# Feed-forward output projections: both parts of x in one matmul of 512 columns, with two adds to the residual

## The chip, the core and the metric

The kernel runs on one core of one Trainium2 chip. A core has TensorE (matmuls, PE in the profile; its weight loads are shown as PEld), VectorE (DVE), ScalarE (ACT), GpSimd (POOL) and SyncE (SP), which here issues the transfers. The metric is the time of one execution on the device in microseconds. Lower is better; the median of several runs is given.

## The reference, cut to what matters

Two blocks of a model for 256 positions and 1024 features, all in float32. Five times in them a feed-forward layer is added to the residual:

```python
# first block, once (ffn)
hn = rmsnorm(h, norm_ffn_g[l])
gu = hn @ w_ffn_in[l]
h = h + (jax.nn.silu(gu[..., :FFN_HIDDEN]) * gu[..., FFN_HIDDEN:]) @ w_ffn_out[l]
...
# second block, two layers, twice in each (ffn1_0, ffn2_0, ffn1_1, ffn2_1)
x = x + 0.5 * swiglu(rmsnorm_2(x, ffn1_norm[layer]), ffn1_w_in[layer], ffn1_w_out[layer])
...
x = x + 0.5 * swiglu(rmsnorm_2(x, ffn2_norm[layer]), ffn2_w_in[layer], ffn2_w_out[layer])
```

The hidden width is 2816 = 22 x 128. Between the layers lie the mixers: two branches and a cross attention in the first block, then a sparse attention (its stage's norm is called mix_0) and a differential attention (mix_1).

## The kernel before, in words

The residual lies turned in HT, features on partitions: 8 blocks of 128 features x 256 positions. Each product is made from two parts of each operand, a high part in the matmul type fp32r and the rest, the low part: weights as WH and WL, activations as XF[:, 0] and XF[:, 1] here (XR, XM, XS, XO in other stages). Three products of the four are summed: high x high, high weight x low activation, low weight x high activation. The helper `mm2` issues these three matmuls, each with its own weight load.

Weights come in units. SP loads a unit into one of three buffers RAW, ScalarE copies its high part to WH (line 1150) as soon as TensorE is done with the unit three before it, VectorE subtracts to get WL (line 1735), and that frees RAW for the next transfer. Each engine has its own program, in an order written out by hand; `asked` and `ahead` place the splits in it. Every `wait_ge` waits for a counted event of another engine (or of the same one).

A feed-forward stage has two halves. In the first, 22 units of 48 matmuls make the hidden values, which go into XF. In the second, the output projection, for each of the 8 blocks m of the output, 22 steps k of three matmuls of 256 columns are summed in columns 0 to 255 of one PSUM bank (of three that are taken in turn, kind "main"); the weights of a block are two units of 704 KB. Then VectorE adds the sum, by the factor 1 or 0.5, to block m of HT (`add_block`, line 1791 or 1793) and signals `hrow`. After that ScalarE and VectorE make the high and low part of the block for the next stage (`chunk_hi`, `chunk_lo`, line 1743) and sum its squares (lines 1761, 1749, 1750 for the last folds). The next stage begins with matmuls that use the blocks in their order, the last blocks last, and then sums the squares over partitions by f32 matmuls (`norm_sum`), which wait for the last fold. After the last stage SP stores each block of HT when it is done (line 2513).

Of the kernel before, what the change touches and what calls it, by code (L numbers as in the profile page):

```python
# [194 lines left out]
def program(nc, A, out):  # L195
# [23 lines left out]
    with ctx:  # L219
# [131 lines left out]
        def F(i):  # L351
            if i == 0:
                return F0
            return FA[:, (i - 1) * 2048:i * 2048] if i <= NA else FB[:, (i - 1 - NA) * 2048:(i - NA) * 2048]

        def tiles(ap, t):
            return ap.rearrange("p (k t) -> p k t", t=t)
# [7 lines left out]
        def par(name, i=None):  # L365
            at, n = PCOLS[name]
            return PAR[:, at:at + n] if i is None else PAR[:, at + i:at + i + 1]
# [5 lines left out]
        def half(buf, n):  # L373
            return buf[:, n * 512:n * 512 + 512]

        def two(buf):
            return tiles(buf[:, 0, :], 256), tiles(buf[:, 1, :], 256)
# [85 lines left out]
        def in_bank(key):  # L463
            return banks[BANK[key]][:, :]
# [25 lines left out]
        def tensor(e, counting):  # L490
# [6 lines left out]
            def take(kind, key):  # L497
                i = kinds[kind][turn[kind] % len(kinds[kind])]
                turn[kind] += 1
                for s, k in emptied.pop(i, ()):  # L500
                    q.wait_ge(s, k)
                BANK[key] = i
                return banks[i]

            def empties(key, *events):
                emptied[BANK[key]] = events

            def mm(o, l, r, start=True, stop=True):
                return e.matmul(o, l, r, start=start, stop=stop)  # L509

            def mm2(o, l, r, start, stop):
                mm(o, l[0], r[0], start, False)
                mm(o, l[0], r[1], False, False)
                return mm(o, l[1], r[0], False, stop)

            def at_k(x, k, a, n):
                return x[0][:, k, a:a + n], x[1][:, k, a:a + n]

            def weights(name, n=256, cols=2048):
                u = U[name]  # L520
                _, _, _, whole = UNITS[u]
                if whole:
                    q.wait_ge(raw[u % NRAW], u)
                    return u, tiles(RAW[:, u % NRAW, 0:cols], n)
                q.wait_ge(lo_done, u)
                return u, tuple(tiles(part, n) for part in split_at(u, cols))
# [9 lines left out]
            def unit_T(name, x, x_name, pieces, *events, kind="main", order=in_time):  # L536
                u, w = weights(name)
                b = take(kind, name)
                for m, k in sorted(((m, k) for m in range(2) for k in range(8)), key=lambda mk: order(*mk)):
                    q.wait_ge(parts, (x_name, k * pieces // 8))  # L540
                    t = mm2(b[:, m * 256:m * 256 + 256], at_k(w, k, m * 128, 128), at_k(x, k, 0, 256), k == 0 and m == 0, k == 7 and m == 1)
                t.then_inc(used.tick(u), 1)
                empties(name, *events)
# [44 lines left out]
            def norm_sum(stage):  # L588

                b = take("aux", ("norm", stage))  # L590
                q.wait_ge(small["con"], 0)
                q.wait_ge(acc, (stage, "all"))
                t = mm(b[:, 0:256], ones128, ACC[:, 0:256])
                if stage in WITH_COLS:
                    for j in range(2):
                        t = mm(b[:, 256 + 2 * j:258 + 2 * j], ACC[:, j * 128:j * 128 + 128], ones128[:, 0:2])
                if stage == "ffn1_0":
                    t = mm(b[:, 256:512], ones128, ACC2[:, 0:256])
                t.then_inc(ssq.tick(stage), 1)
                empties(("norm", stage), (rinv, stage))  # L600

            def ffn(stage, w_in, w_out):
                x = two(XN[stage])
                for c in range(11):
                    unit_T((w_in, c), x, stage, 8, (rscaled, (stage, c)), order=in_time if c else in_order_of_x)
                    if c == 0:
                        norm_sum(stage)
                    unit_T((w_in, 11 + c), x, stage, 8, (ffn_mul, (stage, c)))
                av = tiles(XF[:, 0, :], 256), tiles(XF[:, 1, :], 256)
                for m in range(8):  # L610
                    b = take("main", (w_out, "sum", m))
                    for part in range(2):
                        u, w = weights((w_out, 2 * m + part), 128, 1408)
                        for k in range(11):
                            kk = 11 * part + k
                            q.wait_ge(parts, (stage, "act", kk // 2))
                            t = mm2(b[:, 0:256], at_k(w, k, 0, 128), at_k(av, kk, 0, 256), kk == 0, kk == 21)
                        t.then_inc(used.tick(u), 1)
                    empties((w_out, "sum", m), (hrow, (stage, m)))

# [344 lines left out]
            u, w = weights(name, 48, 384)  # L965
            b = take("main", name)
            for j, k in sorted(((j, k) for j in range(2) for k in range(8)), key=lambda jk: in_order_of_x(*jk)):
                q.wait_ge(parts, ("mix_0", k))
                t = mm2(b[:, j * 48:j * 48 + 48], at_k(xT, k, j * 128, 128), at_k(w, k, 0, 48), k == 0 and j == 0, k == 7 and j == 1)
# [124 lines left out]
            for p in range(11):  # L1094
# [18 lines left out]
                if 0 <= p - 3:  # L1113
# [6 lines left out]
                    b = in_bank(("diff", "o", h // 2))  # L1120
# [601 lines left out]
        def vector(e, counting):  # L1722
# [14 lines left out]
            def asked(name, less=0):  # L1737
                ahead(U[name] + NW - less)
# [29 lines left out]
            def scale(key, u, dst, stage):  # L1768

                q.wait_ge(rinv, stage)  # L1770
                q.wait_ge(used, u)
                e.tensor_tensor(tiles(dst, 256), tiles(in_bank(UNITS[u][0])[:, :], 256), r_of(stage), mult).then_inc(rscaled.tick(key), 1)
# [12 lines left out]
            def add_block(stage, k, src, factor, before):  # L1785

                if before:
                    q.wait_ge(hrow, (before, k))
                h = HT[:, k, :]
                if factor == 1.0:  # L1790
                    e.tensor_tensor(h, h, src, add).then_inc(hrow.tick((stage, k)), 1)  # L1791
                else:
                    e.scalar_tensor_tensor(h, src, factor, h, mult, add).then_inc(hrow.tick((stage, k)), 1)
# [21 lines left out]
            def ffn(stage, w_in, w_out, before, after, factor):  # L1815
                asked((w_in, 0))
                if stage == "ffn1_0":
                    q.wait_ge(rstd, "final2")
                    e.tensor_tensor(R1[:, 0:256], R1[:, 0:256], in_bank(("norm", stage))[:, 256:512], mult).then_inc(cols.tick("final"), 1)
                    q.wait_ge(ln_done, "final2")  # L1820
                    e.tensor_tensor(R1[:, 0:256], R1[:, 0:256], RR, add).then_inc(cols.tick("final2"), 1)
                for c in range(11):
                    asked((w_in, c))
                    o, p = half(F(3), c % 4), half(F(4), c % 4)
                    if c >= 4:
                        q.wait_ge(sr_done, (stage, c - 4))
                    scale((stage, c), U[(w_in, c)], o, stage)
                    asked((w_in, 11 + c))
                    if stage == "ffn1_0" and c < 8:
                        q.wait_ge(rstd, "final")  # L1830
                        q.wait_ge(acc, (stage, "all"))
                        e.scalar_tensor_tensor(HT[:, c, :], HT[:, c, :], par("final_g", c), RR, mult, mult).then_inc(hrow.tick(("final", c)), 1)
                    q.wait_ge(used, U[(w_in, 11 + c)])
                    q.wait_ge(sr_done, (stage, c))
                    e.tensor_tensor(p, p, in_bank((w_in, 11 + c))[:, :], mult).then_inc(ffn_mul.tick((stage, c)), 1)  # L1835
                    q.wait_ge(ffn_mul, (stage, c))
                    low_part((stage, "act", c), p, XF, c * 512, 512)
                for m in range(8):
                    asked((w_out, 2 * m))
                    asked((w_out, 2 * m + 1))  # L1840
                    q.wait_ge(used, U[(w_out, 2 * m + 1)])
                    add_block(stage, m, in_bank((w_out, "sum", m))[:, 0:256], factor, before)
                    if after:
                        chunk_lo(after, m)

# [319 lines left out]
            for n in range(4):  # L2165
                asked(("w_br_attn", n))
                for m in range(2):
                    k = 2 * n + m
# [443 lines left out]
```

## Time and profile before

| | |
|---|---|
| time of the runs, median of 3 | 1685.17 us (1684.91 to 1692.47) |
| span of the profiled execution, first to last instruction | 1678.1 us |
| median of the runs less that span | 7.1 us |
| TensorE matmul busy | 1647.0 us, 98%, 14060 matmuls |
| TensorE weight load busy | 1598.3 us, 95% |
| VectorE busy | 1078.4 us, 64% |
| ScalarE busy | 919.8 us, 55% |
| GpSimd busy | 159.3 us, 9% |
| TensorE clock granted, mean | 0.997 |

The profile is of one execution; the profiled execution's own time is not listed apart from its span, so the third line of the table says how far the span lies below the median. Matmuls overlap in the profile (one of 256 columns lasts 280 ns, and the next starts some 117 ns after it), so the pace is read from starts and counts, not from the durations. Line 509 is the helper that issues a matmul, so matmuls are told apart by their tiles: `bank<-XF,WH` is one of an output projection with high weights.

### The profile page before, as it was taken

How to read it: one execution, taken by the hardware profiler on the slowest of the kernel's cores; microseconds unless marked ns; L12 is line 12 of the kernel's file. 1: busy time of each engine (PE TensorE's matmuls, PEld its weight loads, DVE VectorE, ACT ScalarE, POOL GpSimd, SP SyncE). 2: the span in 40 equal slices, each digit the busy share in tenths (PEclk: the TensorE clock that was granted, in tenths of full speed). 3: DMA queues.
4: the chain of work that ended last, by engine and by line, in shares of the span. 5: the costliest groups of instructions: out<-in, count | busy, mean ns of one | idle time of the engine just before them, and what ended most of it. 6: DMA issues, size and time to landing. Idle time of an engine off the chain costs nothing.

```text
span 1678.1 us, 32155 instructions
## 1 busy us (share of the span) xinstructions
PE 1647.0 (98%) x14060; PEld 1598.3 (95%) x14060; DVE 1078.4 (64%) x1331; ACT 919.8 (55%) x1248; POOL 159.3 (9%) x63
## 2 busy tenths in 40 slices
PE   7999999999999999999999899999999999999999
PEld 7999989999999999999998699999999998799999
DVE  6888868674665567765578856655655557665553
ACT  6966778445444455444487844444443447754432
POOL 0000000000022101220000002210122000012210
PEclk9999999999999999999999999999999999999999
DMA  7554443544355465545542235546554564245544
GB/s 267 185 178 161 142 151 128 199 176 151 129 200 185 157 206 203 185 162 183 199 148 101 102 127 199 178 156 200 202 198 162 173 222 149 103 147 187 186 156 129
DMA packets 44636, 284.12 MB, mean 169 GB/s; under 512 B 4944, under 2 KB 6608, under 8 KB 17744
## 3 DMA queue, kind: packets, MB, share of 16 engines
q1 hardware_dynamic: 44352, 281.99, 48.9%
q8 instruction: 111, 1.82, 0.4%
q14 instruction: 29, 0.24, 0.0%
q10 hardware_dynamic: 144, 0.08, 0.0%
HBM read 281.00 MB, written 1.05 MB: 168 GB/s over the span
## 4 chain that ended last, share of the span: by engine, by line
PE 84%; DVE 7%; ACT 6%; issue 2%; DMA 1%; DVEq 0%; ACTq 0%
PE bank L509 83%; ACT WH L1150 2%; DVE WL L1735 2%; PE bank L658 1%; ACT SB L1273 1%; DVE HT L1791 1%; DVE STAT L1878 0%; ACT XR L1157 0%; DVE XM L1743 0%; ACT FB L1174 0%; ACT XM L1157 0%; DVE FB L1761 0%; DMA RAW<-in_nsa_w_out 0%; DMA PAR<-in_par 0%; DVE SB L1875 0%
## 5 line engine op out<-in xcount | busy, mean ns | idle before, releaser
L1735 DVE TENSOR_TENSOR WL<-RAW,WH 128x2048 fp32r<-128x2048 f32 (+1 forms) x282 | 590.6, 2096 | 288.7 <-ACT WH L1150 288.1
L509 PE MATMUL bank<-XR,WH 128*128 128x256 f32 x3648 | 649.1, 281 | 11.2 <-DVE WL L1920 10.6
L1150 ACT ACTIVATE WH<-RAW 128x2048 fp32r<-128x2048 f32 (+1 forms) x282 | 493.3, 1752 | 230.3 <-PE bank L509 224.2
L509 PEld LDWEIGHTS bank<-XR,WH 128*128 128x128 f32 x3648 | 559.3, 189 | 15.5 <-DVE WL L1920 10.6
L509 PE MATMUL bank<-XR,WL 128*128 128x256 f32 x1824 | 510.8, 280 | 0.0
L509 PEld LDWEIGHTS bank<-XR,WL 128*128 128x128 f32 x1824 | 344.2, 189 | 0.0
L509 PE MATMUL bank<-XF,WH 128*128 128x256 f32 x1760 | 310.7, 280 | 0.0
L509 PE MATMUL bank<-XM,WH 128*128 128x256 f32 x1664 | 296.1, 281 | 3.2 <-DVE XM L1743 1.8
L509 PEld LDWEIGHTS bank<-XF,WH 128*128 128x128 f32 x1760 | 269.0, 188 | 0.0
L509 PEld LDWEIGHTS bank<-XM,WH 128*128 128x128 f32 x1664 | 254.9, 188 | 4.8 <-DVE XM L1743 2.7
L509 PE MATMUL bank<-XF,WL 128*128 128x256 f32 x880 | 246.4, 280 | 0.0
L509 PE MATMUL bank<-XM,WL 128*128 128x256 f32 x832 | 233.2, 280 | 0.0
L2459 POOL TENSOR_TENSOR FA<-FA,R 128x512 f32<-128x512 f32 x33 | 92.3, 2797 | 856.2 <-ACT FA L1250 856.2
L509 PEld LDWEIGHTS bank<-XF,WL 128*128 128x128 f32 x880 | 165.5, 188 | 0.0
L509 PEld LDWEIGHTS bank<-XM,WL 128*128 128x128 f32 x832 | 156.7, 188 | 0.0
L1197 ACT ACTIVATE XF<-FA 128x512 fp32r<-128x512 f32 x55 | 34.8, 632 | 212.4 <-DVE FA L1835 212.4
L509 PE MATMUL bank<-WH,XR 128*128 128x256 f32 (+1 forms) x608 | 112.9, 284 | 0.4 <-ACT FA L1217 0.4
L2459 POOL TENSOR_TENSOR FA<-FA,FB 128x512 f32<-128x512 f32 x22 | 61.2, 2782 | 415.4 <-ACT FA L1250 415.4
L509 PEld LDWEIGHTS bank<-WH,XR 128*128 128x128 f32 x608 | 94.5, 189 | 2.2 <-issue 1.7
L509 PE MATMUL bank<-WL,XR 128*128 128x256 f32 (+1 forms) x304 | 85.2, 280 | 0.0
L1835 DVE TENSOR_TENSOR FA<-FA,bank 128x512 f32<-128x512 f32 x55 | 37.8, 686 | 67.5 <-PE bank L509 57.5
L509 PE MATMUL bank<-XS,WH 128*128 128x256 f32 x384 | 69.5, 283 | 0.9 <-DVE XS L1743 0.9
(278 smaller groups left out, 1592.5 us busy)
## 6 DMA issues: line engine op xcount, KB each, us to landing
RAW<-in_f1i SPq DMA_DIRECT2D x44, 1024.0 KB, 4.8
RAW<-in_f2i SPq DMA_DIRECT2D x44, 1024.0 KB, 4.9
RAW<-in_w_in SPq DMA_DIRECT2D x35, 1024.0 KB, 4.9
RAW<-in_w_ffn_in SPq DMA_DIRECT2D x22, 1024.0 KB, 4.8
RAW<-in_f1o SPq DMA_DIRECT2D x32, 704.0 KB, 4.1
RAW<-in_f2o SPq DMA_DIRECT2D x32, 704.0 KB, 4.1
RAW<-in_diff_w_in SPq DMA_DIRECT2D x12, 1024.0 KB, 4.9
RAW<-in_w_ffn_out SPq DMA_DIRECT2D x16, 704.0 KB, 4.1
```

Source lines behind the costliest of these rows:

```text
L509: return e.matmul(o, l, r, start=start, stop=stop)
L658: t = e.transpose(b[:, c * 128:c * 128 + 128], slot(name, i)[:, c * 128:c * 128 + 128], ident)
L1150: e.activation(split_at(u, cols)[0], RAW[:, u % NRAW, 0:cols], ACT.Copy).then_inc(hi_done.tick(u), 1)
L1197: e.activation(buf[:, 0, at:at + n], src, ACT.Copy).then_inc(xhi.tick(key), 1)
L1273: e.activation(s[:, a:z], s[:, a:z], ACT.Exp, scale=slope(name, 2 * p + n), bias=st[:, n, j:j + 1], accum_out=st[:, n, 2 + j:3 + j]).then_ ...
L1735: e.tensor_tensor(lo, RAW[:, u % NRAW, 0:cols], hi.bitcast(f32), sub).then_inc(lo_done.tick(u), 1)
L1791: e.tensor_tensor(h, h, src, add).then_inc(hrow.tick((stage, k)), 1)
L1835: e.tensor_tensor(p, p, in_bank((w_in, 11 + c))[:, :], mult).then_inc(ffn_mul.tick((stage, c)), 1)
L2459: e.tensor_tensor(tiles(half(F(4), c % 4), 256), tiles(half(F(3), c % 4), 256), r_of(stage), mult).then_inc(sr_done.tick((stage, c)), 1)
```

## The change

The matmul with the high weights now streams both parts of the activations at once, 512 columns in two runs of 256, and writes all 512 columns of the bank. The matmul with the low weights adds to columns 0 to 255 as before. Columns 256 to 511 then hold the high-weight product of the low part. VectorE adds first this half, then the other, to the residual; the second add waits for the first, and `hrow` of the block is the second's.

```diff
@@ tensor, ffn
-                av = tiles(XF[:, 0, :], 256), tiles(XF[:, 1, :], 256)
+                av = XF[:, :, :].rearrange("p z (k t) -> p z k t", t=256)
                 for m in range(8):
                     b = take("main", (w_out, "sum", m))
                     for part in range(2):
@@
                         for k in range(11):
                             kk = 11 * part + k
                             q.wait_ge(parts, (stage, "act", kk // 2))
-                            t = mm2(b[:, 0:256], at_k(w, k, 0, 128), at_k(av, kk, 0, 256), kk == 0, kk == 21)
+                            wh, wl = at_k(w, k, 0, 128)
+                            mm(tiles(b[:, :], 256), wh, av[:, :, kk, :], kk == 0, False)
+                            t = mm(b[:, 0:256], wl, av[:, 0, kk, :], False, kk == 21)
                         t.then_inc(used.tick(u), 1)
@@ vector, ffn
                     q.wait_ge(used, U[(w_out, 2 * m + 1)])
-                    add_block(stage, m, in_bank((w_out, "sum", m))[:, 0:256], factor, before)
+                    b = in_bank((w_out, "sum", m))
+                    add_block((stage, "hi"), m, b[:, 256:512], factor, before)
+                    add_block(stage, m, b[:, 0:256], factor, (stage, "hi"))
```

## Rows read from the trace of the kernel before

**Rows 1.** The page: span, and busy time of each engine with its share.

```profile
span 1678.1 us, 32155 instructions
...
PE 1647.0 (98%) x14060; PEld 1598.3 (95%) x14060; DVE 1078.4 (64%) x1331; ACT 919.8 (55%) x1248; POOL 159.3 (9%) x63
```

**Rows 2.** The chain that ended last, in order: start us, us, what.

```profile
452.49 413.57 PE bank L509 x3498
...
994.86 406.86 PE bank L509 x3442
...
1492.55 182.99 PE bank L509 x1538
```

**Rows 3.** Busy time by stretch, instructions with XF alone: first and last projection.

```profile
570.60:632.80 62.20, 62.12 (x528) 61.93 (x528) 0.69 (x1) 0.63 (x1) 1.00 0.58 195
...
1612.70:1675.60 62.90, 62.82 (x528) 62.62 (x528) 0.69 (x1) 0.63 (x1) 1.00 0.45 148
```

**Rows 4.** Order of time, PE in the first projection: start us, us, what.

```profile
600.07 0.28 PE L509 MATMUL bank<-XF,WL 128*128 128x256 f32 x1
...
605.71 0.28 PE L509 MATMUL bank<-XF,WL 128*128 128x256 f32 x1
```

**Rows 5.** Busy time, first projection: PE, PEld, DVE, ACT, POOL, clock, DMA, GB/s.

```profile
570.60:632.80 62.20, 62.20 (x532) 62.20 (x531) 37.11 (x36) 31.77 (x34) 0.00 (x0) 1.00 0.58 195
```

**Rows 6.** Half clock after ffn1_0: busy PE with granted clock; starts.

```profile
825.40:827.40 2.00, 2.00 (x10) 0.50 0.78 197
...
825.94 0.41 PE L509 MATMUL bank<-XR,WL 128*128 128x256 f32 x1
...
827.22 0.41 PE L509 MATMUL bank<-XR,WL 128*128 128x256 f32 x1
```

**Rows 7.** Order of time: matmuls of 48 columns after ffn1_0.

```profile
818.60 0.19 PE L509 MATMUL bank<-WH,XR 128*128 128x48 f32 x1
...
818.63 0.27 PE L509 MATMUL bank<-WL,XR 128*128 128x48 f32 x1
...
819.97 0.27 PE L509 MATMUL bank<-WL,XR 128*128 128x48 f32 x1
```

**Rows 8.** Groups by shape, PE: count, busy us, mean ns, idle before.

```profile
L509 PE MATMUL bank<-XF,WH 128*128 128x256 f32 x1760 | 310.7, 280 | 0.0
...
L509 PE MATMUL bank<-XF,WL 128*128 128x256 f32 x880 | 246.4, 280 | 0.0
...
L509 PE MATMUL bank<-TMP,CON 128*128 128x512 f32 x44 | 22.5, 600 | 1.2 <-ACT TMP L1230 1.2
...
L509 PE MATMUL bank<-FB,FA 128*128 128x256 f32 x32 | 7.6, 379 | 0.0
```

**Rows 9.** Order of time: the norm sum's f32 matmuls after ffn.

```profile
638.18 0.59 PE L509 MATMUL bank<-FB,CON 128*128 128x256 f32 x2
638.61 0.59 PE L509 MATMUL bank<-FA,CON 128*128 128x256 f32 x2
```

**Rows 10.** Order of time, DVE at the seam ffn to ffn1_0.

```profile
630.92 2.29 DVE L1735 TENSOR_TENSOR WL<-RAW,WH 128x2048 fp32r<-128x2048 f32 x1 [0.79 <-ACT WH L1150]
633.13 0.41 DVE L1791 TENSOR_TENSOR HT<-HT,bank 128x256 f32<-128x256 f32 x1
...
637.11 0.42 DVE L1750 TENSOR_TENSOR FB<-FB 128x256 f32<-128x256 f32 x1
```

**Rows 11.** Order of time at the seam ffn1_1 to mix_1.

```profile
1363.33 0.69 DVE L1761 TENSOR_TENSOR FB<-FB 128x512 f32<-128x512 f32 x1
1364.06 0.43 DVE L1750 TENSOR_TENSOR FB<-FB 128x256 f32<-128x256 f32 x1
...
1366.87 0.60 PE L509 MATMUL bank<-FB,CON 128*128 128x256 f32 x2
```

**Rows 12.** Order of time at the end of the kernel.

```profile
1675.56 0.42 DVE L1793 SCALAR_TENSOR_TENSOR HT<-bank,HT 128x256 f32<-128x256 f32 x1 [7.41 <-PE bank L509]
1676.01 0.33 SPq L2513 DMA_DIRECT2D out<-HT  x1
```

**Rows 13.** Busy PE in 100 us of the first halves of ffn and ffn2_1.

```profile
460.00:560.00 100.00, 100.00 (x859) 1.00 0.55 185
...
1500.00:1600.00 100.00, 100.00 (x845) 1.00 0.54 183
```

## The prediction

> **What bounds the kernel now.** I read the page first, then the chain that ended last, then the stretches of the five output projections one by one, and last the seams where a projection hands over to the next stage. The page says that TensorE's matmul row is busy 98% of a span of 1678.1 us [rows 1]. A share that high can hide a second bound, so the chain comes next: it runs through TensorE alone for 413.57 us, 406.86 us and 182.99 us [rows 2], and those three stretches contain all five projections. No other engine ends a wait inside them. A nanosecond taken off a matmul of a projection is therefore a nanosecond off the span, until something else becomes late.
>
> Inside a projection TensorE does nothing but the 528 matmuls of the stage. From the first start to the last end it takes 62.12 us, the same to 0.01 us in four of the stages, and 62.82 us in the last [rows 3]. Take off the last matmul's own 0.28 us and divide by 527 intervals: 117.3 ns between starts in four stages, 118.7 ns in the fifth, 117.6 ns in the mean of the five. The starts themselves agree: from the WL matmul at 600.07 to the one 16 steps of k later, at 605.71, is 5.64 us, or 352.5 ns for the three matmuls of a step [rows 4].
>
> Other engines have room there. In the first projection, the fullest of the five, VectorE is busy 37.11 of 62.20 us and ScalarE 31.77 [rows 5].
>
> **What a matmul costs beyond its columns.** Each matmul is a weight load of 128 columns and a stream of 256. The trace has a place at half clock (0.50 granted, so 1.2 of 2.4 GHz, after a run of very short matmuls): there two steps of k take 1.28 us, 213.3 ns a matmul [rows 6], exactly 256 ticks of 1.2 GHz. This type streams a column a tick. At full clock 256 ticks are 106.7 ns, so of the 117.6 ns some 10.9 are not columns, and they exist only at full clock.
>
> Is that excess the weight load? With only 48 columns to stream, twelve matmuls take 1.34 us, 112 ns each [rows 7]; that is what the load alone sets. 117.6 is above it, so the load alone does not set the pace. A plain f32 matmul behaves differently: 256 columns take 379 ns and 512 take 600 [rows 8], some 0.86 ns or two ticks a column, and of the norm sum's f32 matmuls of 256 columns (512 ticks) two starts lie 0.43 us apart, 0.215 each [rows 9], only 2 ns above the ticks, with the same weight load beneath. So in that type a stream of 512 ticks hides a load fully.
>
> **The change, part by part.**
>
> *Two matmuls of 256 columns become one of 512.* Per k the WH weights are loaded once instead of twice and stream 512 columns; the WL matmul stays. The columns are the same 768. What goes is one load and one start per k: 8 blocks x 22 k x 5 stages = 880 of each. The trace has no 512-column matmul of this type, so I bound it. From above by the same type: 117.6 + 106.7 for 256 more ticks = 224.3 ns. From below by the f32 row with the same 512 ticks: 215 ns. A step of k costs 352.8 ns now; with the WL matmul's 117.6 it would cost 341.9 or 332.6. I take 224.3, because the excess is seen in this type alone, and nothing shows that a longer stream drops it. Saving: 10.9 ns x 880 = 9.6 us; at the other bound 20.2 ns x 880 = 17.8 us.
>
> The Trainium skill, page "TensorE: Matmul & The Clock Gate", section "Back-to-back issue gap", gives a warm gap of columns/2.4 plus 2.5 ns. The f32 starts agree with it (0.215 us for 512 ticks) [rows 9], the projections do not: 117.6 ns against its 109.2. Taken whole it speaks against this change, since only 2.5 ns x 880 = 2.2 us could then be saved, an estimate from that page; the measured 117.6 rules that form of it out.
>
> *The moving operand is now two runs* of 256 columns, one from each part of XF. No row has such a read. I cost it at nothing, since a run of 256 columns is read at full rate today; what it costs if that fails is rival C.
>
> *VectorE adds twice.* An add takes 0.42 us [rows 10], and a dependent operation starts 0.04 us after the one before (1363.33 + 0.69 to 1364.06) [rows 11], so the second add ends 0.46 us later. That is 8 x 0.46 = 3.7 us more per stage; the 25 us in which VectorE idles there cover it. Both adds wait for the same last matmul as the one add does now. Queued behind them on VectorE are the low part for the next stage, the square sums and the next weight split, and ScalarE's high part waits for the second add. The splits run about a unit ahead of TensorE, so within a stage nothing of this reaches it. The bank comes free 0.46 us later and is wanted again two blocks, some 15 us, on. SP's weight loads are paced by the splits and move with them; POOL does nothing in these stretches [rows 5].
>
> *The five seams*, where the last block's add counts:
> - ffn to ffn1_0 is the tightest. The add starts at 633.13, behind a split begun at 630.92; the last fold starts at 637.11 and takes 0.42 us [rows 10]; the norm's first matmul starts at 638.18 [rows 9], so 0.65 us are spare. The chain comes 0.46 us later, and 0.12 us more against a TensorE whose last unit is 11 x 10.9 ns shorter while the split keeps its length: 0.58. That nearly fits; with that matmul's weight load ahead of it I allow 0.05 us.
> - ffn1_1 to mix_1: the fold ends at 1364.49, the norm starts at 1366.87 [rows 11], so 2.4 us are spare. The seams after ffn1_0 and ffn2_0 have the same shape and at least 2.0 us. They cost nothing.
> - ffn2_1 to the end has no cover: the add starts at 1675.56, the store is issued at 1676.01 [rows 12], and now comes 0.46 us later.
>
> **Sum.** -9.6 + 0.05 + 0.46 = -9.1 us. The profiled span is 1678.1 us; the median of the runs, 1685.2 us, stands 7.1 above it, which I take as what lies around the span, unchanged. 1685.2 - 9.1 = **1676.1 us**, 0.54% faster.
>
> A scatter lies on top that no edit pays for: the same in-stage code runs through 859 matmuls in 100 us of one stage and 845 in another [rows 13], 2 ns a matmul, so one stage of 1056 such matmuls falling into the other rhythm is 2.1 us. The change shifts every later start, so I allow 2 to 3 us either way.
>
> **Rivals.**
> - *A, the whole excess goes.* The long stream hides its load as the f32 one does: 215 ns, a saving of 17.8, net 17.3 us, 1667.9 us. For it: the f32 starts, and that the excess is absent where the stream lasts longer. Against: at half clock the load is slower too, and the excess is this type's alone. The gap formula of the page above, taken for the 512-column matmul only, gives 215.8 ns and so nearly this result. Chance 0.28.
> - *B, no gain.* The excess belongs to the columns (this type streams 256 in 117.6 ns), so 512 take 235.2. Then only the adds are left: +0.5 us, 1685.7. For it: an excess that vanishes at half clock looks like a feed that can't keep up at full clock. Against: the 48-column row shows none of it, which is weak, since there the load decides. Chance 0.14.
> - *C, slower.* The jump between the two runs interrupts the stream. Priced by the shortest interval between starts that the rows hold, 0.03 us (818.60 to 818.63) [rows 7]: 880 x (30 - 10.9) + 0.5 = +17.3 us, 1702.5. It decides from 10.9 ns on, and makes more than 0.5% from 19.9 ns. At worst the stream drains first, 280 - 117 = 163 ns by the duration of one matmul [rows 8], +134 us. Against it: one jump among 512 columns, with 1 KB a partition on each side. Chance 0.05.
> - My forecast holds 0.50; 0.03 is left for a weight transfer that becomes late, as TensorE would use up a unit of 704 KB in 3.76 us instead of 3.88.
>
> **How the numbers follow.** Faster or slower by over 0.5% (8.4 us, about what a measurement of this kernel can tell from no change) means below 1676.7 or above 1693.6. My case straddles the first: 0.28 of its 0.50 falls below. With A and its scatter, faster is 0.55. Same: 0.22 + 0.01 + 0.14 + 0.02 = 0.39. Slower 0.06. The range takes in A up to a little of its scatter, from 1666, and reaches up to B's near side, 1685, which leaves out C, half of B and a quarter of A. My own case alone is 1674 to 1679.
>
> **What the new profile would show.** 880 matmuls of XF and WH with 128x512, mean near 280 + 107 = 387 ns, and 880 of XF and WL; 352 matmuls a projection, from first start to last end near 62.12 - 176 x 0.0109 = 60.2 us. 58.6 us would be A, 62.1 B, and above 64 C. 80 adds of the projections to HT instead of 40, the last store some 0.46 us further from the last matmul, and no idle TensorE at the seams but the 0.05 us ahead of ffn1_0's norm. I am wrong if the 512-column matmul is off 224 ns by more than 3, or if a seam opens.

## The result, and the profile after

The changed kernel takes 1683.02 us (median of 22 runs, 1674.68 to 1689.61), the kernel before 1689.38 us (median of 22, 1682.23 to 1696.25). The ratio is 0.9965, with a 95% interval of 0.9951 to 0.9978: by it 5.9 us faster, between 3.7 and 8.3 (the two medians alone lie 6.4 us apart). The forecast was 9.1 us, a ratio of 0.9946, just outside that interval. Measured from the 1685.17 us that stood ahead of the prediction, the ratio gives 1679.3 us where 1676.1 had been forecast: a gain, but one within the 0.5% that count as no change here.

The page of the profiled execution (1686.05 us), as in [rows 1]: the span, then busy time, share and instructions of each engine.

```profile
span 1684.2 us, 30435 instructions
...
PE 1652.2 (98%) x13180; PEld 1566.1 (93%) x13180; DVE 1095.1 (65%) x1371; ACT 919.5 (55%) x1248; POOL 159.2 (9%) x63
```

The edit is there in full: 880 matmuls and 880 weight loads fewer (14060 to 13180), and 40 more VectorE operations (1331 to 1371). But this span is 6.1 us *longer* than the span of before, for a kernel that is faster in the median. The explanation comes below; first the stage that was changed. The chain of waits (start, us, what) has the same three stretches as [rows 2], so TensorE still sets the time in all five projections.

```profile
452.02 415.97 PE bank L509 x3146
...
998.71 407.40 PE bank L509 x3090
...
1498.52 182.70 PE bank L509 x1362
```

Busy time by stretch, the matmuls with XF alone, five projections: length, busy PE with count, granted clock, DMA share, GB/s. [rows 3] are the same view of before.

```profile
571.20:633.00 61.80, 61.19 (x352) 1.00 0.56 193
756.30:818.00 61.70, 61.19 (x352) 1.00 0.56 189
1118.80:1181.00 62.20, 61.18 (x352) 1.00 0.58 193
1304.60:1367.00 62.40, 61.18 (x352) 1.00 0.53 183
1620.00:1682.00 62.00, 61.19 (x352) 1.00 0.44 148
```

61.19 us, where 60.2 was the forecast, 58.6 rival A and 62.1 rival B. The groups by shape (count, busy us, mean ns of one, idle before) show the new matmul at 392 ns, not 387:

```profile
L509 PE MATMUL bank<-XF,WH 128*128 128x512 f32 x880 | 305.3, 392 | 0.0
...
L509 PE MATMUL bank<-XF,WL 128*128 128x256 f32 x880 | 246.0, 280 | 0.0
```

And the starts themselves, in order of time (start, us, what), to hold against [rows 4]:

```profile
600.06 0.39 PE L509 MATMUL bank<-XF,WH 128*128 128x512 f32 x1
600.29 0.28 PE L509 MATMUL bank<-XF,WL 128*128 128x256 f32 x1
600.40 0.39 PE L509 MATMUL bank<-XF,WH 128*128 128x512 f32 x1
...
605.61 0.39 PE L509 MATMUL bank<-XF,WH 128*128 128x512 f32 x1
```

From 600.06 to 605.61 are 16 steps, 346.9 ns each; in the mean over all starts of a projection, the next matmul begins 229.2 ns after a 512-column one and 117.5 ns after a 256-column one, so a step is 346.7 ns. Before, a step took 352.0 ns in four projections and 356.0 in the fifth. Added up from the first start to the last, the five projections took 309.88 us before and take 304.52 now: **5.36 us less**, 0.93 in each of four and 1.63 in the last, which had run in a slower rhythm before.

The seam from ffn to ffn1_0, VectorE first and then the norm sum's matmuls, against [rows 9, 10]:

```profile
630.71 2.29 DVE L1737 TENSOR_TENSOR WL<-RAW,WH 128x2048 fp32r<-128x2048 f32 x1 [0.28 <-ACT WH L1152]
632.92 0.87 DVE L1793 TENSOR_TENSOR HT<-HT,bank 128x256 f32<-128x256 f32 x2
...
637.35 0.42 DVE L1752 TENSOR_TENSOR FB<-FB 128x256 f32<-128x256 f32 x1
...
637.90 0.62 PE L509 MATMUL bank<-FB,CON 128*128 128x256 f32 x2
638.36 0.59 PE L509 MATMUL bank<-FA,CON 128*128 128x256 f32 x2
```

The two adds take 0.87 us where one took 0.41. The last fold now ends at 637.77, only 0.13 us ahead of the norm's matmuls (0.65 before: 637.11 + 0.42 to 638.18); their first pair takes 0.62 us instead of 0.59, so the seam loses about 0.03 us. The end, against [rows 12]:

```profile
1681.24 0.88 DVE L1795 SCALAR_TENSOR_TENSOR HT<-bank,HT 128x256 f32<-128x256 f32 x2 [6.74 <-PE bank L509]
1682.15 0.33 SPq L2517 DMA_DIRECT2D out<-HT  x1
```

The store is issued 0.91 us after the add begins, 0.45 before: 0.46 us, as forecast.

**Where the two spans differ.** Projections and tail give -5.36 + 0.46 = -4.9 us, yet this span is 6.1 us longer. Two things lie on top, in code that the change doesn't touch. After the 48-column matmuls behind ffn1_0, TensorE's granted clock fell to 0.50, that is from 2.4 to 1.2 GHz, for 10.2 us instead of 3.4. The same 10 us by the view of busy time, first after, then before (count of matmuls, granted clock):

```profile
820.60:830.60 10.00, 10.00 (x46) 0.50 0.63 233
```

```profile
824.20:834.00 9.80, 9.80 (x71) 0.83 0.72 249
```

With the other such places the half clock adds up to 23.9 us up to the last matmul, against 10.2 before; half of the difference, an estimate of what that costs where TensorE sets the pace, is 6.8 us. And the first halves of the stages ran at other paces: here ffn2_1's, with 835 matmuls in 100 us where [rows 13] have 845.

```profile
1505.00:1605.00 100.00, 100.00 (x835) 1.00 0.53 183
```

Over the six long runs of such matmuls (the five first halves and one near the start of the kernel) the differences come to +4.2 us (from -0.7 to +1.3 each). -4.9 + 6.8 + 4.2 = +6.1, which is the difference of the spans. Neither belongs to the change: 10.2 us of half clock stand at that seam in experiments e3 and e4 below too, which have the 256-column matmuls of before, and over many runs the mean granted clock is 0.992 to 0.993 for the kernel before (17 runs beside e1, 23 beside e10) and for the changed one (22 runs above, 12 in e10) alike. They are what a single profile happens to catch. So before's profiled execution, with a span of 1678.1 us, was a short one among its runs, and a difference of two spans would have told the wrong sign. The stage by itself, and medians of many runs, tell the right one.

### The profile page after: what moved, and what is told of

Read it like the earlier page. It is cut to its first block, busy times and chain, and to the rows that moved or that the text cites. A ratio compares the mean times of both kernels' runs of the same rounds, so it can differ in the third digit from the quotient of the medians.

```text
span 1684.2 us, 30435 instructions
## 1 busy us (share of the span) xinstructions
PE 1652.2 (98%) x13180; PEld 1566.1 (93%) x13180; DVE 1095.1 (65%) x1371; ACT 919.5 (55%) x1248; POOL 159.2 (9%) x63
## 4 chain that ended last, share of the span: by engine, by line
PE 86%; DVE 6%; ACT 5%; issue 2%; DMA 1%; DVEq 0%; ACTq 0%
PE bank L509 85%; ACT WH L1152 2%; DVE WL L1737 2%; PE bank L660 1%; DVE HT L1793 0%; ACT SB L1275 0%; ACT XM L1159 0%; DVE XM L1745 0%; ACT XR L1159 0%; ACT FB L1176 0%; DVE FB L1763 0%; DVE STAT L1882 0%; DMA RAW<-in_nsa_w_out 0%; DMA PAR<-in_par 0%; DVE FA L2178 0%
## 5 line engine op out<-in xcount | busy, mean ns | idle before, releaser
L509 PE MATMUL bank<-XF,WH 128*128 128x512 f32 x880 | 305.3, 392 | 0.0
L509 PEld LDWEIGHTS bank<-XF,WH 128*128 128x128 f32 x880 | 165.2, 188 | 36.3
L1159 ACT ACTIVATE XR<-HT,PAR 128x256 fp32r<-128x256 f32 x40 | 19.6, 507 | 97.0 <-DVE HT L1795 78.3
```

What stands on the lines that cost most here:

```text
L1159: e.activation(two(XN[stage])[0][:, k, :], src, ACT.Copy, scale=gain(stage, k)).then_inc(xhi.tick((stage, k)), 1)
```

## The experiments

The question is why a 512-column matmul costs 229 ns, 5 more than the forecast and 14 more than rival A. Three theories of the excess over one column a tick: **load** (each weight load or start costs some 11 ns, the forecast's basis), **columns** (this type streams each column slower than a tick, rival B), and **jump** (the two runs of the moving operand cost something, rival C's mechanism at a small size). Diffs are against the changed kernel unless said otherwise; ratios are to the kernel before.

### e1_joined: no jump

XF is laid out so that the two parts of a step lie side by side, one run of 512.

```diff
-                av = XF[:, :, :].rearrange("p z (k t) -> p z k t", t=256)
+                av = joined()
...
-                            mm(tiles(b[:, :], 256), wh, av[:, :, kk, :], kk == 0, False)
+                            mm(b[:, :], wh, av[:, kk * 512:kk * 512 + 512], kk == 0, False)
```

> The changed kernel, with XF laid out so that the high and the low part of each step k lie side by side: the matmul of 512 columns reads one run instead of two. In the changed kernel it takes 229 ns from start to start, the matmul of 256 columns 117.4, a step of k 346.7. Theory 'jump' (the two runs cost the 5 ns by which it missed 224): 224 ns, a step of 341.5, a projection some 60.0 us from first start to last end, 4.5 us less over five than in the changed kernel. Theory 'columns' (part of the excess grows with the columns, about 0.02 ns each): 229 ns and 61.2 us a projection, as in the changed kernel, and the same time within 0.1%.

Busy time of the first projection, XF alone:

```profile
569.90:632.00 62.10, 61.17 (x352) 1.00 0.58 195
```

61.17 to 61.19 us in the five, a step of 346.7 ns, 229.2 for the long matmul: the changed kernel's numbers. Time 1682.72 us against 1685.93, ratio 0.9972 [0.9958, 0.9987]. The jump costs nothing.

### e3_jump256: the jump with the shapes of before

Three 256-column matmuls a step again, each reading two runs of 128, and one add. Other columns than the reference's are multiplied.

```diff
-                            mm(tiles(b[:, :], 256), wh, av[:, :, kk, :], kk == 0, False)
-                            t = mm(b[:, 0:256], wl, av[:, 0, kk, :], False, kk == 21)
+                            mm(o2, wh, xz[:, :, 0:128], kk == 0, False)
+                            mm(o2, wh, xz[:, :, 128:256], False, False)
+                            t = mm(o2, wl, xz[:, :, 0:128], False, kk == 21)
```

> The kernel before, with each moving operand of 256 columns of the projections read as two runs of 128, one from each part of XF. The columns are other ones than the reference's, so the output is not its. Theory 'jump': each of the three matmuls rises from 117.4 by some 5 ns, a step of k from 352 to 367, a projection from 62.1 to 64.7 us. Theory 'columns': nothing moves, 352 ns and 62.1 us.

Steps of 352.0 ns in three projections and 356.0 in two, the two rhythms that before shows; 1685.74 us against 1685.93. The jump is free here too, and the rhythm of a projection changes from one kernel's execution to the next without an edit to account for it.

### e2_both512: a longer stream under every load

Laid out as in e1; the matmul with the low weights streams 512 columns too, which adds the fourth product, low by low.

```diff
-                            t = mm(b[:, 0:256], wl, av[:, 0, kk, :], False, kk == 21)
+                            t = mm(b[:, :], wl, av[:, kk * 512:kk * 512 + 512], False, kk == 21)
```

> As the run with joined parts, but the matmul with the low weights streams 512 columns too, so that the fourth product, low by low, is added: two matmuls of 512 in a step, each with its weight load beneath. If the excess comes from a load that is barely ready, 512 columns hide it on both sides: 215 to 216 ns each, a step of 431. If each start costs a fixed 10.9 ns: 224 each, 448. If part of it grows with the columns: 229 each, 458. The step decides what a 512-column matmul costs without a 256-column neighbour.

In order of time, then the busy time of the first projection:

```profile
599.69 0.39 PE L515 MATMUL bank<-XF,WH 128*128 128x512 f32 x1
599.92 0.39 PE L515 MATMUL bank<-XF,WL 128*128 128x512 f32 x1
600.16 0.40 PE L515 MATMUL bank<-XF,WH 128*128 128x512 f32 x1
```

```profile
571.00:655.00 84.00, 82.63 (x352) 1.00 0.45 153
```

234.3 ns from start to start, twice the 117.3 of before's 256 columns, less 0.3, and 1791.15 us in all. A step takes 468.6 ns, more than columns was expected to make it; half as many loads for each column save nothing at all. This speaks for columns, at 0.458 ns each instead of a tick's 0.417, and against load.

### e5_384: a size in between

Laid out as in e1; the long matmul streams 384 columns; half of the product of high weights and low activations is left out.

```diff
-                            mm(tiles(b[:, :], 256), wh, av[:, :, kk, :], kk == 0, False)
+                            mm(b[:, 0:384], wh, av[:, kk * 512:kk * 512 + 384], kk == 0, False)
```

> As the run with joined parts, but the matmul with the high weights streams only 384 columns; half of the product with the low part is left out, and VectorE adds a block of 256 columns twice. Between 256 (117.4 ns, 10.7 over its ticks) and 512 (229 ns, 16 over) this gives a third point. Excess that grows with columns: 160 + 13.4 = 173 ns, a step of 291. A fixed cost a start: 160 + 10.7 = 171, a step of 288. Hidden once the stream outlasts the load: 160 + 2.5 = 162.5, a step of 280.

```profile
570.80:623.00 52.20, 51.78 (x352) 1.00 0.66 221
```

That is the first projection by busy time. A step takes 293.3 to 294.5 ns, of which the 384 columns take 176.6: 0.460 ns a column, as before's 256 have 0.458. Proportional again. Time 1636.49 us, with a quarter fewer columns in the long matmul than the change has.

### e8_grouped: the same matmuls in another order

Per unit, first eleven matmuls of 512 columns, then eleven of 256: the same count, loads, columns and adds as the change.

```diff
-                            wh, wl = at_k(w, k, 0, 128)
-                            mm(tiles(b[:, :], 256), wh, av[:, :, kk, :], kk == 0, False)
-                            t = mm(b[:, 0:256], wl, av[:, 0, kk, :], False, kk == 21)
+                            mm(tiles(b[:, :], 256), at_k(w, k, 0, 128)[0], av[:, :, kk, :], kk == 0, False)
+                        for k in range(11):
+                            kk = 11 * part + k
+                            t = mm(b[:, 0:256], at_k(w, k, 0, 128)[1], av[:, 0, kk, :], False, kk == 21)
```

> The changed kernel with the same matmuls and the same loads in another order: within each weight unit first the eleven matmuls of 512 columns, then the eleven of 256. If a load and a start fewer is what saved 5 ns a step, nothing changes: 346 ns a step, 61.2 us a projection. If the excess belongs to the columns alone (234.3 ns for 512 as when both matmuls had 512, 117.4 for 256) and the 5 ns came only from 512 and 256 alternating, the gain goes: 351.7 ns a step, 62.0 us a projection, as before the change.

Busy time of the first projection, then order of time in it:

```profile
569.80:633.00 63.20, 62.23 (x352) 1.00 0.57 193
```

```profile
600.83 2.73 PE L509 MATMUL bank<-XF,WH 128*128 128x512 f32 x11
603.40 1.47 PE L509 MATMUL bank<-XF,WL 128*128 128x256 f32 x11
```

Eleven long ones take 603.40 - 600.83 = 2.57 us; in the mean of the trace a long one takes 233.8 ns and a short one 118.9. A step of k costs 352.7 ns, 62.2 us a projection, in all five alike: the whole gain is gone, with the loads still gone. Time 1686.76 us against 1685.6 in one run each. So the change's 5 ns a step do not come from the missing load; they come from the long and the short matmul in turn.

### e6_onecol: the same stream from one address

Every matmul of the projections streams one column repeated; the output is another one.

```diff
-                            mm(b[:, :], wh, av[:, kk * 512:kk * 512 + 512], kk == 0, False)
+                            mm(b[:, :], wh, av[:, kk * 512:kk * 512 + 1].to_broadcast([128, 512]), kk == 0, False)
```

(The minus line is e1's; the short matmul is edited alike.)

> The kernel with joined parts, but every matmul of the projections streams one and the same column over and over (256 or 512 times), so the output is not the reference's. Matmuls, loads and columns are as many. If the excess per column is the reading of the moving operand from SBUF, it goes: 216 ns for 512, 109 to 112 for 256, a step near 327. If it lies in the array, in the type or in the sums' bank, it stays: 346.

```profile
570.80:630.00 59.20, 58.24 (x352) 1.00 0.60 202
```

58.24 us in the first projection. The long matmul takes 216 to 217 ns, 3 over its ticks, the short one 113 to 114, about what the weight load alone sets in [rows 7], and a step 330.0 ns. Type, weights, loads and columns are those of the change; only that new data is brought in for each column is missing, and with it goes the excess. Whether the repeated address or the repeated data does it, this run doesn't separate. Time 1669.64 us.

What other engines and transfers do at the same time could slow the reads as well. The kernel before has a stretch without them, the last 5 us of its last projection (busy time of PE, PEld, DVE, ACT, POOL, then clock, DMA share, GB/s):

```profile
1670.00:1675.00 5.00, 5.00 (x44) 5.00 (x43) 0.00 (x0) 0.00 (x0) 0.00 (x0) 1.00 0.00 0
```

VectorE, ScalarE and GpSimd are idle there and nothing is transferred, and the starts lie 118.7 ns apart, as in the whole of that projection. The excess is not their doing.

### e7_bf16: half the bytes

Both operands of the projections in bf16, side by side as in e1; the products are coarser.

```diff
-            return XF[:, :, :].rearrange("p z n -> p (z n)")
+            return XF[:, :, :].rearrange("p z n -> p (z n)")[:, 0:FF * 2].bitcast(mybir.dt.bfloat16)
```

(Against e1; the weights are the upper halves of WH and WL.)

> The kernel with joined parts, but the parts of the activations are written as bf16 and the weights are read as bf16 (the upper halves of WH and WL), so the projections' products are coarser than the reference's. Columns, loads and order stay. If the excess belongs to the fp32r type, 512 columns take 216 ns, 256 some 109 to 112, a step near 327; if to any stream with a load beneath, 346.

Groups by shape:

```profile
L515 PE MATMUL bank<-XF,WH 128*128 128x512 bf16 x840 | 274.9, 379 | 0.0
...
L515 PE MATMUL bank<-XF,WL 128*128 128x256 bf16 x880 | 239.9, 273 | 2.2
```

215 to 216 ns and 109 ns from start to start, 1662.5 us. Forty records of the long matmul are missing in the trace, so the projection's pace is taken from its first and last start: 56.88 us, less the last long matmul's 216 ns over 175 steps, is some 324 ns a step. Two bytes a column show no excess either.

The Trainium skill, page "TensorE: Matmul & The Clock Gate", section "Back-to-back issue gap", gives columns/2.4 + 2.5 ns for the warm gap of a matmul by itself; 215.8 ns for 512 columns is an estimate from it. e6 and e7 agree with it (216 to 217, 215 to 216); e2's fp32r stream does not (234.3), and there the measurement decides. The Trainium skill, page "SBUF — State Buffer", section "A bandwidth-pool intuition that's wrong (but worth ruling out)", has some 614 GB/s for a moving operand in bf16. e7 comes to 128 x 512 x 2 bytes in 216 ns = 607 GB/s, which agrees; e2 to 128 x 512 x 4 bytes in 234.3 ns = 1119 GB/s.

### e4_beside: the adds alone

Three 256-column matmuls as before, but the product of high weights and low activations goes to columns 256 to 511, so that both adds are needed.

```diff
-                            mm(tiles(b[:, :], 256), wh, av[:, :, kk, :], kk == 0, False)
+                            mm(b[:, 0:256], wh, av[:, 0, kk, :], kk == 0, False)
+                            mm(b[:, 256:512], wh, av[:, 1, kk, :], False, False)
```

> The second half of the change alone: three matmuls of 256 columns as before the change, but the sum with the low part beside the other in the bank, and both adds on VectorE. A step stays at 351.3 to 355 ns, a projection at 62.1 us; the last store comes 0.46 us after where it would, and at the seam from ffn to ffn1_0 at most 0.05 us of TensorE is lost. Rival: the adds hold something back inside the projections, and they become longer than 62.1 us by more than the 0.7 us that lie between the two rhythms seen.

The end, in order of time:

```profile
1683.08 0.88 DVE L1796 SCALAR_TENSOR_TENSOR HT<-bank,HT 128x256 f32<-128x256 f32 x2 [6.85 <-PE bank L509]
1683.99 0.33 SPq L2518 DMA_DIRECT2D out<-HT  x1
```

0.91 us from add to store, as after; steps of 352.0 ns in four projections and 356.0 in one, as before. So the adds cost the tail's 0.46 us and nothing inside the projections. At the seam from ffn to ffn1_0 the expectation misses:

```profile
637.91 0.27 PE L509 MATMUL bank<-XR,WL 128*128 128x256 f32 x1
638.32 0.70 PE L509 MATMUL bank<-FB,CON 128*128 128x256 f32 x2
```

The norm's first matmul starts 0.41 us after the one before it (0.12 before), its pair takes 0.70 us, and the seam is 0.40 us longer than before's, not 0.05. The last folds are late because ScalarE's copy of a weight unit waited for its transfer until 629.25; in the kernel before and in the changed one the same copy waits for TensorE alone, until 628.96 and 628.75. In e1, e8 and e10, which have both adds too, this seam loses 0.03 us at most. One run doesn't tell whether the adds made that transfer late. Time 1687.89 us against 1685.6, one run each, too few to tell 2 us.

### e10_changed_again: the change once more

> The changed kernel once more, on the same chip and against the same runs of before as the kernel with bf16 corrections. From the trace: five projections at 304.5 us between starts in place of 309.9, 0.46 us later at the end, so 4.9 us less: ratio 0.997, and 346 ns a step whatever the rhythm of the other stages. Rival: the gain is larger than the projections show (0.9965 measured first), and the stages between hold part of it: ratio at or below 0.995 with the same 346.

1683.54 us (12 runs) against 1689.78 (23), ratio 0.9968 [0.9945, 0.9991]; the five projections add up to 304.52 us, as the first time. The 4.9 us of projections and tail are a ratio of 0.9971, inside this interval and the first one, so nothing here asks for a gain elsewhere; the 0.995 of the rival lies at the very edge of both.

### e9_bf16low: fewer bytes where precision allows

Against the kernel before: the two correcting products in bf16 (the low parts written as bf16, the high parts beside them read as the upper halves of the fp32r values), three matmuls of 256 columns and one add.

```diff
+                            hi, top, lo = w[0][:, k, :], tiles(upper(split_at(u, 1408)[0]), 128)[:, k, :], tiles(unit_lo(u, 1408), 128)[:, k, :]
+                            mm(b[:, 0:256], hi, xh[:, kk, :], kk == 0, False)
+                            mm(b[:, 0:256], top, xl[:, kk, :], False, False)
+                            t = mm(b[:, 0:256], lo, xt[:, kk, :], False, kk == 21)
```

> The kernel before with one add, and three matmuls of 256 columns a step, but the two correcting products of the projections in bf16: the low parts are written as bf16, and the high parts beside them are read as bf16 through the upper halves of the fp32r values. If the moving read limits by bytes per column, the matmul on bf16 low parts takes 109 ns, and the one on upper halves, two bytes out of each four, 109 as well if only the bytes taken count: a step 117.4 + 218 = 335, a projection some 59.2 us, 14.5 us less than before over five, 9 less than the changed kernel: ratio to before 0.991. If a strided read counts as four bytes: that matmul stays at 117, a step 343, a projection 60.7, ratio 0.995. If switching between types costs as a drained stream does, some 90 ns a switch and two a step: a step above 500, over 2% slower than before.

One step, in order of time:

```profile
600.15 0.29 PE L524 MATMUL bank<-XL,WH 128*128 128x256 bf16 x1
600.27 0.28 PE L524 MATMUL bank<-XF,WLB 128*128 128x256 bf16 x1
600.30 0.36 PE L524 MATMUL bank<-XF,WH 128*128 128x256 f32 x1
600.51 0.28 PE L524 MATMUL bank<-XL,WH 128*128 128x256 bf16 x1
```

Starts 0.12, 0.03 and 0.21 us apart, 353.4 to 355.7 ns a step: no gain. 1690.43 us against 1689.78, ratio 1.0000 [0.9983, 1.0018]. Something takes back what the two bytes should give: the strided reads of the upper halves, or the change of type twice in a step. Strided reads of weights alone are not it, since e7 reads all its weights so at 109 and 216 ns; between the strided moving operand and the change of type no run here decides.

### e11_wide: the same pattern in the first halves too

The first halves of the feed-forward stages get the 512/256 pair as well, in two banks a unit; ScalarE copies one half of each sum and VectorE adds the other.

```diff
-                    unit_T((w_in, 11 + c), x, stage, 8, (ffn_mul, (stage, c)))
+                    unit_wide((w_in, 11 + c), XN[stage], stage, (wsum, (stage, c, 1)))
...
+                    e.activation(tiles(TMP[:, c % 2, :], 256), in_pair((w_in, 11 + c))[:, :, 1, :], ACT.Copy).then_inc(wcopy.tick((stage, c, 1)), 1)
...
+                    e.tensor_tensor(tiles(o, 256), v[:, :, 0, :], tiles(o, 256), add).then_inc(wsum.tick((stage, c, 0)), 1)
```

> The changed kernel, with the first halves of the five feed-forward stages done in the same manner: each unit takes two banks, each step streams 512 columns for the high weights and 256 for the low ones, ScalarE copies one half of a sum out of the bank and VectorE adds the other (11 x 2 copies and as many adds more a stage). If 512 and 256 in turn cost 346 ns a step wherever they stand, 5 x 352 such steps at 346 in place of 350 to 360 take 7 to 20 us away, 10 at the mean rhythm of 351.7: ratio to before 0.991. Rivals: the pattern of 346 ns belongs to the projections and the first halves stay at 351 or more (0.997), or the longer way through ScalarE and VectorE makes TensorE wait between units (above 0.997).

In order of time, inside a first half and at the end of another; then TensorE's waits by what ended them (us in total, times, longest us):

```profile
699.70 0.39 PE L516 MATMUL PS<-XR,WH 128*128 128x512 f32 x1
...
700.05 0.39 PE L516 MATMUL PS<-XR,WH 128*128 128x512 f32 x1
...
1304.29 0.28 PE L516 MATMUL PS<-XR,WL 128*128 128x256 f32 x1
1306.08 0.50 PE L516 MATMUL PS<-XF,WH 128*128 128x512 f32 x1 [1.51 <-DVE TMP L1876]
```

```profile
PE PS L516 <- DVE HT L1824: 4.6, 1, 4.6
PE PS L516 <- DVE TMP L1876: 3.0, 2, 1.5
PE PS L516 <- DVE WL L1768: 2.9, 3, 1.4
PE PS L516 <- DVE FA L1805: 2.9, 1, 2.9
```

The pattern holds there (346 to 347 ns a step: 228 to 229 and 117.5 to 118.7). But TensorE now waits for VectorE: 4.6 us ahead of the first such stage for an add to the residual, twice 1.5 us ahead of a projection for the last hidden values, 2.9 us in three waits for a weight split, and 2.9 us in the mixer after ffn1_1 for a scaling. Together that is 13.4 us; in the kernel before, the only one of these kinds is the split's, with 0.4 us. More work on VectorE is not all of it: ahead of the first stage VectorE does just what it does in the changed kernel, where TensorE goes on at 445.20 while two adds are still to come; here it stands from 445.95 to 450.83. That a wide unit needs two banks, one of them not yet read out, fits, but no run isolates it. At the end of the 4.6 us (from 450.6) and just behind the 2.9 us in the mixer (from 1396.1) the granted clock is 0.50 for 3.4 us each; over the runs it is 0.991 in the mean, against 0.993 before. What the pattern could give is 352 steps x 5 stages x 5.3 ns = 9.3 us. 1689.06 us against 1689.93, ratio 0.9999 [0.9981, 1.0016]: the gain is turned into new waits, and the change's own with it. No version tried beats the change.

## Why the prediction was right and wrong

**What bounds the kernel** was read rightly: TensorE alone, in the same three stretches, and what the steps lost in the five projections came off their length one for one.

**What a matmul costs beyond its columns** is the step that failed. The prediction read 117.6 ns as 106.7 of columns and 10.9 that a load or a start costs, and so priced 512 columns at 117.6 + 106.7 = 224.3, "because the excess is seen in this type alone, and nothing shows that a longer stream drops it". The runs showed that the excess grows with the stream: 117.3 (before), 176.6 (e5) and 234.3 ns (e2) for 256, 384 and 512 columns, 0.458, 0.460 and 0.458 ns a column. It is gone when the same stream comes from one address (e6) or has two bytes a column (e7). That is rival B's mechanism, "a feed that can't keep up at full clock". By the prediction's own sign it is wrong here: the 512-column matmul is 5 ns off 224.

The row of half clock [rows 6], from which the prediction took a column a tick, couldn't tell load from columns. In the profile after, half clock set in while the 48-column matmuls still ran (first fence): 18 of them take 3.85 us there, some 213 ns each, where they took 112 at full clock. So at half clock the load alone sets the pace that 256 columns have. The evidence that was missing stands in e11 (second fence), where 512 columns ran at half clock:

```profile
820.54 0.39 PE L509 MATMUL bank<-WL,XR 128*128 128x48 f32 x1
...
824.39 0.39 PE L509 MATMUL bank<-WL,XR 128*128 128x48 f32 x1
```

```profile
451.61 0.63 PE L516 MATMUL PS<-XR,WH 128*128 128x512 f32 x1
452.04 0.41 PE L516 MATMUL PS<-XR,WL 128*128 128x256 f32 x1
```

The next start comes 0.43 us after the long one, 0.833 ns a column and twice the 213 of a load, without excess. A feed that needs 0.458 ns a column fits that.

**The saving.** By rival B alone there would have been none. There were 5.3 ns a step (352.0 to 346.7), half of the 10.9 forecast, since the long matmul takes 229.2 ns, not 224.3. Five times 0.93 us is 4.65 us, and 0.70 more comes from the last projection, which ran at 356.0 ns a step before, a rhythm that e3 and e4 show without the change: 5.36 us instead of 9.6. And what is left is not the saved load either: e8 keeps the loads saved and loses the gain. That a long and a short stream in turn take 5 ns less than the same two in groups is shown; why they do, and why 384 and 256 in turn don't (e5), stays open. That the measured time still lies within the prediction's range, 1666 to 1685 us, is luck: the feed takes the whole priced saving away, and a gain that nobody had priced gives half of it back.

**The moving operand in two runs** at nothing: right (e1, e3). **VectorE's second add**: 0.46 us, hidden in the stage and exposed at the end, right (e4). **The seams**: 0.03 us at the tightest, where 0.05 was allowed; at the other three between stages no wait was opened. The tight one depends on more than the sum had in it: with the same adds it lost 0.40 us in e4, behind a late transfer.

**The sum** was 4.2 us too far down: a step was put at 341.9 ns and takes 346.7, and 880 x 4.8 ns is that. Its base was off as well, unnoticed: it took 7.1 us for what lies around the span, and it is 1686.05 - 1684.2 = 1.85 us; the rest was that the profiled execution of before was shorter than those whose median stood beside it. As the saving was subtracted from the median, this did no harm.

**The chances** put faster by over 0.5% ahead at 0.55. The two cases that carried it, the forecast's lower part and rival A, both rested on the load. Rival A's support, the f32 norm sums at 215 ns for 512 ticks [rows 9], was sound as a number and misleading as a neighbour: f32 takes two ticks a column, so its 256 columns are spread over 215 ns, 0.84 ns each, slower than the 0.458 that an fp32r column needs. B's mechanism, at 0.14, deserved far more, though its "no gain" didn't come either.

## What to carry to other kernels

Before pricing a merged instruction, ask whether the excess over the ideal belongs to each instruction or to each element: a row of another size decides (here 384 and 512 columns against 256). A row at another clock decides only if nothing else sets the pace there: here the load alone took as long at half clock as the 256 columns. Take the effect of a small edit from the stage itself, first start to last start, and the verdict from many runs: the spans of two single profiles differed here by 6.1 us in the wrong direction.

## What the runs showed of the hardware

- An fp32r matmul of 128 partitions streams at about 0.458 ns a column at full granted clock (2.18 columns a ns, 1119 GB/s by e2), not at a column a tick; in bf16, or from one address, it is 0.42 (216 ns for 512). At half clock it is a column a tick, 0.833 ns (e11).
- A weight load of 128 fp32r columns alone sets 112 ns a matmul at full granted clock and 213 ns at half (48-column matmuls, before and after).
- The 117 to 119 ns of a 256-column matmul don't depend on other engines or transfers: with all of them idle it stays at 118.7 (before, 1670 to 1675 us).
- 512 and 256 fp32r columns in turn take 346.7 ns, in groups of eleven 352.7 (e8); 384 and 256 in turn show no such gain (e5).
- The same code runs in one of a few rhythms: first halves of stages show 116.7, 117.3, 117.8, 118.7 and 120.0 ns from start to start, projections 352.0 or 356.0 ns a step. What picks the rhythm stays open.
- After the 48-column matmuls behind ffn1_0 the granted clock was at 0.50 (1.2 of 2.4 GHz) for 3.4 to 10.2 us, differently in executions of much the same program (3.4 before, 10.2 in e3, 6.8 in e1). The time of a run goes with its mean granted clock, as four runs show: those of the change at 0.989 took 1687.7 and 1689.6 us, at 0.997 1674.7 and 1675.8. That spread, 15 us, is nearly three times what the change is worth.
